# Reordering loads, hooks and accumulator pairs between the stages of a two-block transformer kernel

**Profile.** How to read it: one execution, slowest core, us unless ns; L and a number is a source line. 1 busy time by engine, 2 the same in 40 slices (tenths; PEclk the granted TensorE clock), 3 DMA queues, 4 the chain that set the end, 5 groups by cost and what they waited for, 6 DMA issues and landing times.

```text
span 2938.3 us, 33379 instructions
## 1 busy us (share of the span) xinstructions
PE 2814.9 (96%) x12846; PEld 2098.3 (71%) x12846; DVE 1466.4 (50%) x1673; ACT 1185.9 (40%) x1536; POOL 12.9 (0%) x20
## 2 busy tenths in 40 slices
PE   7999999999999999999999999999999998889896
PEld 6887777777787888888887788787887773333332
DVE  4443665546655555555556744577654563212122
ACT  4443555644344444444444644545444441000001
POOL 0000000000000000000000000000000000000000
PEclk9999999999999999999999999999999999999999
DMA  7765644556556555555555475545455447999997
GB/s 278 277 211 194 241 156 168 186 182 249 206 184 217 186 186 185 180 184 179 187 184 174 173 269 193 207 158 194 168 199 182 144 168 314 419 414 412 420 415 313
DMA packets 115648, 672.70 MB, mean 229 GB/s; under 512 B 12061, under 2 KB 17613, under 8 KB 40656
## 3 DMA queue, kind: packets, MB, share of 16 engines
q1 hardware_dynamic: 85696, 612.41, 56.7%
q10 hardware_dynamic: 27552, 46.69, 4.5%
q0 software_dynamic: 2288, 12.08, 1.1%
HBM read 647.51 MB, written 28.35 MB: 230 GB/s over the span
## 4 chain that ended last, share of the span: by engine, by line
PE 82%; DMA 9%; DVE 4%; ACT 3%; issue 1%; DVEq 1%; ACTq 0%; SPq 0%; PEldq 0%; PEld 0%
PE PS L285 22%; PE PS L283 22%; PE PS L284 22%; PE PS L1933 6%; DMA WIDE<-in_w_up 4%; DMA WIDE<-in_w_down 3%; DMA WIDE<-in_w_gate 2%; DVE LO L241 1%; PE PS L307 1%; PE PS L1871 1%; ACT HI L239 1%; PE PS L1396 1%; PE PS L880 0%; PE PS L1550 0%; PE PS L1576 0%
## 5 line engine op out<-in xcount | busy, mean ns | idle before, releaser
L241 DVE TENSOR_TENSOR LO<-RAW,HI 128x1024 fp32r<-128x1024 f32 x776 | 940.6, 1223 | 873.7 <-ACT HI L239 868.7
L283 PE MATMUL PS<-HI,XH 128*128 128x512 f32 (+1 forms) x3104 | 1238.3, 399 | 17.4 <-DVE LO L241 9.5
L285 PE MATMUL PS<-HI,XL 128*128 128x512 f32 (+1 forms) x3104 | 1224.0, 394 | 0.0
L284 PE MATMUL PS<-LO,XH 128*128 128x512 f32 (+1 forms) x3104 | 1218.9, 393 | 0.0
L239 ACT ACTIVATE HI<-RAW 128x1024 fp32r<-128x1024 f32 x776 | 811.2, 1057 | 818.7 <-PE PS L285 747.0
L283 PEld LDWEIGHTS PS<-HI,XH 128*128 128x128 f32 (+1 forms) x3104 | 578.6, 186 | 159.0 <-DVE LO L241 13.4
L284 PEld LDWEIGHTS PS<-LO,XH 128*128 128x128 f32 (+1 forms) x3104 | 579.0, 187 | 139.1 <-issue 2.9
L285 PEld LDWEIGHTS PS<-HI,XL 128*128 128x128 f32 (+1 forms) x3104 | 578.5, 186 | 137.7
L1933 PE MATMUL PS<-WIDE,XS 128*64 128x512 f32 x1024 | 231.2, 596 | 38.6 <-DMA WIDE<-in_w_up 25.8
L1933 PEld LDWEIGHTS PS<-WIDE,XS 128*64 128x64 f32 x1024 | 76.8, 136 | 177.4 <-issue 177.0
L1933 PE MATMUL PS<-WIDE,Y 128*64 128x512 f32 x512 | 116.7, 597 | 9.6 <-ACT Y L1987 5.5
(11 more groups left out here) (348 smaller groups left out, 1355.1 us busy)
## 6 DMA issues: line engine op xcount, KB each, us to landing
RAW<-in_w_in SPq DMA_DIRECT2D x132, 1024.0 KB, 4.9
RAW<-in_w_mlp_in SPq DMA_DIRECT2D x64, 1024.0 KB, 4.9
RAW<-in_w_mlp_out SPq DMA_DIRECT2D x64, 1024.0 KB, 4.8
WIDE<-in_w_gate SPq DMA_DIRECT2D x64, 1024.0 KB, 13.4
WIDE<-in_w_up SPq DMA_DIRECT2D x64, 1024.0 KB, 13.7
WIDE<-in_w_down SPq DMA_DIRECT2D x64, 1024.0 KB, 13.7
RAW<-in_w_out SPq DMA_DIRECT2D x32, 1024.0 KB, 4.8
RAW<-in_xattn_wkv SPq DMA_DIRECT2D x32, 1024.0 KB, 4.9
```

The source lines that it names most:

```text
L241: dve.tensor_tensor(r["lo"][:, hl, :], r["raw"][:, k, :], r["hi"][:, hl, :].bitcast(F32), ALU.subtract).then_inc(lo_done, 1)
L283: pe.matmul(o, xh, wh, start=kt == 0, stop=False)
L284: pe.matmul(o, xh, wl, start=False, stop=False)
L285: mm = pe.matmul(o, xl, wh, start=False, stop=kt == kn - 1)
```

**Timings so far.**

- median of 3 runs (lowest to highest): 2939.88 us (2938.07 to 2941.32)
- profiled execution, its own time: 2939.88 us
- its span: 2938.3 us
- PE (TensorE matmul) busy: 2814.9 us, 96%
- DVE (VectorE) busy: 1466.4 us, 50%
- ACT (ScalarE) busy: 1185.9 us, 40%
- HBM read, written: 647.51 MB, 28.35 MB
- chain that ended last, by engine: PE 82%, DMA 9%, DVE 4%, ACT 3%

**Reference program.**

```python
# first block
h = rms_norm(x, norm_mix)
(a_q, a_kc, a_vc, ..., a_gate, b_q, b_k, b_v, c_q, c_k, c_v, merge_gate) = split(h @ w_in)
o_a = nsa_attention(a_q, a_kc, a_vc, ..., a_gate, cmp_pos, cmp_w1, cmp_w2, bias_a)  # compressed keys: gelu(blocks @ w1) @ w2
o_b = banded_attention(b_q, b_k, b_v, bias_b, 128, sinks)
o_c = moba_attention(c_q, c_k, c_v, bias_c)
y = einsum('bsmc,mcd->bsmd', stack([o_a, o_b, o_c]), w_branch)
x = x + sum(sigmoid(merge_gate) * y, axis=2) @ w_out
x = x + square(relu(rms_norm(x, norm_mlp) @ w_mlp_in)) @ w_mlp_out
x = rms_norm(x, norm_final)
# second block
u, q_in, f_in, i_in, g_in = split(rmsnorm(x, norm_mix_2) @ w_in_2)
mixed = concatenate([causal_pool_mixer(u), hgrn2_mixer(q_in, f_in, i_in, g_in)])
x = x + mixed @ w_out_2
x = x + memory_cross_attention(rmsnorm(x, norm_xattn_2), rmsnorm(mem, norm_mem_2), wq, wk, wv, wo)
h = rmsnorm(x, norm_ffn_2)
x = x + hierarchical_moe(h, router_group, router_expert, w_gate, w_up, w_down)  # top 1 group, top 2 of its 4 experts
return rmsnorm(x, norm_final_2)
```

**Patch.** It reorders, and adds or removes no arithmetic. The four loads of the input X go ahead of the first weight tile instead of between the first four tiles; the second chunk of X is transposed ahead of the first products instead of behind block 0, and the later chunks one hook earlier. In the unit that carries the gate weights, the hooks of the compressor and of the gate logits change places. In attention the exponentials and the probabilities move one hook later, the last gate unit uses pair 0, and the wide load is appended to its hook. `project_add` uses the pairs 1, 0, 1, 0. In the recurrence the steps from the first factors on move one hook earlier. In the routing, `token_lo(c)` moves from behind the transposes of the next chunk to the hook of its own chunk's router product.

```diff
-        def stream_load(plan, beside):
+        def stream_load(plan):
...
-                        if isinstance(first, int) and first < RAW_SLOTS:
-                            beside(k)
...
+        small_load([a["w_in_gates"]], 24)
+        x_in = [ctx.enter_context(nc.semaphore(f"x_in{c}")) for c in range(4)]
+        for c in range(4):
+            t = slice(c * 512, (c + 1) * 512)
+            sp.dma_start(X[:, :, t], a["x"][0].rearrange("(h p) n -> p h n", p=P)[:, :, t]).then_inc(x_in[c], 16)
+        dve.sem_inc(lo_done, RAW_SLOTS)
+        pe.sem_inc(pe_done, HL_SLOTS)
+        stream_load(plan[:-2])
         ld[2].inc(act.dma_start(IDENT[:, :], a["ident"]), 16)
         ld[2].inc(act.dma_start(GAIN[:, :, :].rearrange("p g k -> p (g k)"), a["gains"]), 16)
-        small_load([a["w_in_gates"]], 24)
-        x_in = [ctx.enter_context(nc.semaphore(f"x_in{c}")) for c in range(4)]
-        dve.sem_inc(lo_done, RAW_SLOTS)
-        pe.sem_inc(pe_done, HL_SLOTS)
-
-        def input_rows(c):
-
-            t = slice(c * 512, (c + 1) * 512)
-            sp.dma_start(X[:, :, t], a["x"][0].rearrange("(h p) n -> p h n", p=P)[:, :, t]).then_inc(x_in[c], 16)
-
-        stream_load(plan[:-2], input_rows)
...
-        first_T(0)
         for b in range(LEAD):
+            if b < 2:
+                first_T(b)
             split(b)
...
-        hooks1 = {0: lambda: first_T(1), 2: lambda: first_T(2), 4: lambda: first_T(3), 5: sums_of_input, 6: bias_table}
+        hooks1 = {1: lambda: first_T(2), 3: lambda: first_T(3), 5: sums_of_input, 6: bias_table}
...
-        s = gate_unit(0, {0: gate_weights, 1: lambda: gate_logits(0), 2: lambda: gate_logits(DK // 2), 3: lambda: compress_in(0),
-                          4: gate_values, 5: lambda: compress_in(1)})
+        s = gate_unit(0, {0: gate_weights, 1: lambda: compress_in(0), 3: lambda: gate_logits(0), 4: lambda: compress_in(1),
+                          5: lambda: gate_logits(DK // 2), 7: gate_values})
...
-            hooks = {0: [transposes], 1: [logits], 2: [lambda: exps(0)], 3: [lambda: exps(1)], 4: [probs], 6: [probs_T], 7: [values]}
+            hooks = {0: [transposes], 1: [logits], 3: [lambda: exps(0)], 4: [lambda: exps(1)], 5: [probs], 6: [probs_T], 7: [values]}
...
-                    hk[2].insert(0, lambda k={2: 0, 4: 1, 5: 2, 6: 3}[n]: wide_load(k))
+                    hk[2].append(lambda k={2: 0, 4: 1, 5: 2, 6: 3}[n]: wide_load(k))
...
-            gate_unit(n // 9, both(hk)).end()
+            gate_unit(0, both(hk)).end()
...
-                pair = c % 2
+                pair = (1, 0, 1, 0)[c]
...
-                k = 7 + 2 * n
+                k = 6 + 2 * n
...
-            last = 8 + 2 * len(levels)
+            last = 7 + 2 * len(levels)
...
             rows_T_of_x(c)
-            if c:
-                token_lo(c - 1)
             column_sums(c, squares=SQUARES)
             token_hi(c)
...
             router_part(c)
+            token_lo(c)
...
         rows_T_of_x(3)
-        token_lo(2)
         column_sums(3, squares=SQUARES)
```

**Estimate beforehand.** The prediction took TensorE, busy 96% of the span, to bound the touched stages. Its terms summed as -3.2 + 11.2 = +8.0 us, giving 2948 us, between 2938 and 2956.

**Effect.** The kernel now needs 0.8% more time.

The changed kernel took 2962.35 us (median of 4 runs, 2960.71 to 2963.21) against 2938.98 us before: slower by 23.4 us, a ratio of 1.008 with a 95% interval of 1.0067 to 1.0093. The span of its profiled execution is 2961.2 us, TensorE is busy 2824.0 us of it. That is 9.1 us more than before for the same 12846 matrix instructions, at a mean granted clock of 0.991 instead of 0.994. Its lines are numbered a few lower than before: L281 to L283 are the three products of `gemm` (L283 to L285 before), L945 the transposes of attention's probabilities (L949), L1392 the recurrence's products (L1396), L459 a store's eviction (L461), L466 an addition to X (L468).

What follows compares the result with a forecast made beforehand.

Steps and rivals of the forecast that it cites:

- the term for attention: Attention stage: later exponentials leave their probabilities little slack before TensorE needs them, +0.5 us.
- The wait of 5.20 us for the gate weights' low parts: Gate weights' unit: TensorE's idle time keeps its size, now waiting for the compressor's input, estimated to land near 281.
- The accumulator pairs: Last gate unit, merge, projections: three new waits for a store and two for an addition, one overlapping, +7.0 us.
- all other terms of the sum: Everything but attention's +0.5: front -3.2, accumulator pairs +7.0, recurrence +1.4, routing tail +2.3 us.
- The gain from the earlier loads of X and the new order in the gate weights' unit: Front: second set of transposes moves into idle time, -1.2 us; wait ahead of the compressor's product goes, -2.
- The recurrence's steps one hook earlier: Recurrence: first products wait longer for their factors, second products less, +1.4 us for both groups.
- its rule: Touched stages: with TensorE busy 96% of the span, a piece counts only if it opens or closes a TensorE wait.
- The low copies in the routing tail: Routing tail: chunk 2's low copy, ahead of the last addition on VectorE, waits for ScalarE's high copy, +2.3 us.

**Why the prediction was wrong: one term of eleven microseconds was put at half of one.**

I forecast 2948 us, slower by 8; the change measured 2962.35 us, slower by 23.4. The direction was right, the size was not.

**The main cause** is the hook order of attention: exponentials and probabilities each one hook later. Alone on the kernel before it cost 13.2 us (2952.32 us, ratio 1.0045, 1.0031 to 1.0060); put back in the changed kernel it gave 14.2 us back (2948.14 us). In the trace of the changed kernel, TensorE waits 10.3 us in eight units for the probabilities, and not at all before.

**The step that failed** is the term for attention: "The later exponentials of attention leave their probabilities little slack: +0.5". It blamed the exponentials and left out that the probabilities move as well. The runs showed that late exponentials alone cost nothing: with them just as late but the probabilities right behind them, the kernel took 2938.84 us (ratio 0.9999, 0.9989 to 1.0008), and the waits were 0.3 us. With the exponentials early and only the probabilities one hook later, it took 2945.45 us (1.0023, 1.0014 to 1.0033), with 6.3 us of waits. Both together made 10.3 us of waits. Two things stand ahead of the probabilities in their new place that the term did not count.

- One operation more on VectorE. The probabilities of hook 5 stand behind the low part of the next block, 1.23 us, which itself waits for ScalarE's high part. That is what costs by itself.
- A second wait on ScalarE, in two units. In the first and third attention units the second half of the exponentials now stands behind the copies of the compressed probabilities, which wait for transposes on TensorE. In the third the last exponential began 3.8 us later (447.46 instead of 443.70), and ScalarE makes the high part only after it. There TensorE waits 2.5 us instead of the 0.7 with early exponentials; in the other six units late exponentials change the wait by at most 0.4 us either way. This half of the account is read from the traces, as no run moved the copies alone.

The table load for the exponential ran before while ScalarE waited for the maxima, and now stands in front of the exponentials; but the first unit, without it, waits 2.51 us and the third, with it, 2.50. The Trainium skill, "ScalarE: Activation LUTs", section "What ACT_TABLE_LOAD costs", gives about 1283 ns for the load; the trace agrees with 1.28 us.

**What was right.** The wait of 5.20 us for the gate weights' low parts kept its size under another name: 5.3 us, for the compressor's input. That input was estimated to land near 281 us, and the transposes that wait for it started at 280.90. The accumulator pairs were priced at +7.0: waits of products for a store's eviction went from 1.7 us (one) to 5.7 (four), and two of 1.4 us for an addition are new, 6.8 us more.

With the attention hooks put back, the kernel measured 2948.14 us, 9.3 us over the kernel before, where all other terms of the sum made 7.5. That nearness is partly luck: two of these terms, for the recurrence and for the routing tail, were 3.0 and 2.5 us too small as measured alone. The parts as read (a gain of 3.8 at the front, costs of 6.8, 4.4 and 4.8) add to 12.2, or to 10.4 with the 3.0 us by which the tail's own stretch grew, and not to 9.3; each of the runs leaves some 3 us either way.

**What was mis-sized beside it.** The gain from the earlier loads of X and the new order in the gate weights' unit was taken as 3.2 us and came to 3.8 by the start of attention. The recurrence's steps one hook earlier were put at +1.4 and alone measured +4.4 (1.5 to 7). In the changed kernel its first products waited 3.3 instead of 1.6 us in each of two groups, and the granted clock of the 30 us around that wait was 0.94 and 0.89, where it had been 1.00. In the kernel with the recurrence alone shifted, products of 512 columns behind the second group's wait took 0.63 us each before they came back to 0.39. The Trainium skill, "TensorE: Matmul & The Clock Gate", section "What's actually happening", says that the throttled clock is the default state and that activity releases it; these rows agree.

The forecast had counted idle time only there, by its rule that a piece counts only if it opens or closes a wait of TensorE. But the busy time grew too: by 9.1 us over the span for the same instructions, 4.0 of it in the recurrence with the projection behind it and 3.4 in the tail, the two stretches whose granted clock fell.

The low copies in the routing tail, put ahead of the additions, were priced at +2.3; alone they measured +4.8 us (ratio 1.0014, 1.0004 to 1.0023), and the tail's stretch was 3.0 us longer in the profiled execution, which is the safer figure, as that execution also lost 2.8 us in attention, which the edit does not touch. The order of the additions behind the copies was seen rightly (VectorE idles 2.45 us for the high copy), but for one addition, where two are held up: the transposes behind them wait 2.1 and 2.2 us, where one waited 1.0 before. Other waits of the tail shrank, so that in sum TensorE idles only 0.9 us more there; its busy time grew by 2.2 us, at a clock of 0.84 instead of 0.88.

**What stays open.** How the 13.2 us of the attention hooks divide beyond the 10.3 us of waits was not settled: the profiled execution of that edit also waited 1.6 us longer for a load that the edit does not touch, at a lower clock behind it. When the hooks were put back, 11.2 of the 14.2 us came in the attention stage (255.13 to 243.98 us); the other 3 came in later stages whose program is the same, and are not explained. The front and the accumulator pairs were read from the traces alone.

**What to carry to other kernels.**

When a piece of work is moved to a later slot of an engine that runs in program order, list what stands ahead of it in the new slot (the split of the next block, a table load, copies that wait for another engine) and find which of these ends last; then compare the new end with the start of the consumer, unit by unit. Here a slack of 1.1 us in one unit did not cover a low part of 1.23 us and the wait of that low part for its high part. Two moves on one chain are priced together: one of them was free here, the other cost 6.4 us, both 13.2.

**What the runs showed of the hardware that was not expected.**

Waits of one length were not followed by one clock. In the kernel with only the recurrence shifted, sixteen products took 2.05 us behind the 3.31 us wait of the first group (granted clock 1.00 over the 30 us around it) and 2.63 us behind the 3.30 us of the second (0.94); in the changed kernel the second group's sixteen took 3.78 us, at 0.89. A mean between the levels of 1.2 and 2.4 GHz says that part of the stretch ran at the lower one. And one DMA wait differed between kernels that are the same up to that place: the first attention unit waited 1.4 us for its rows in the kernel before, 3.2 us in the one with only the tail changed, with a granted clock of 0.97 and 0.89 over the 30 us around it, and 2.8 us more from the start of attention to the store of the last gate unit. A difference of 3 us in a span of 2940 can therefore come from a stage that the edit does not touch.
